# Moving three element-wise operations between ScalarE and VectorE, and reordering VectorE's turn, in a software-pipelined recurrent stage

**Profile.** How to read it: one execution, slowest core, us unless ns; L and a number is a source line. 1 busy time by engine, 2 the same in 40 slices (tenths; PEclk the granted TensorE clock), 3 DMA queues, 4 the chain that set the end, 5 groups by cost and what they waited for, 6 DMA issues and landing times.

```text
span 1712.8 us, 30967 instructions
## 1 busy us (share of the span) xinstructions
PE 1612.5 (94%) x10611; PEld 1457.1 (85%) x10611; DVE 1182.5 (69%) x2355; ACT 709.7 (41%) x1560; POOL 393.2 (23%) x304
## 2 busy tenths in 40 slices
PE   6899999998699999997889999999899999999999
PEld 5799999998689999997889999999846777777778
DVE  7964674585699999998667476484587666666661
ACT  4322212225866777752343343343443333333330
POOL 4400000044665555554320000003111111111110
PEclk8999999999799999999999999999999999999999
DMA  5431221243333333325431121124323322332212
GB/s 171 130 113 55 82 75 59 73 144 105 92 111 109 103 103 109 101 79 167 107 123 60 51 90 52 62 80 131 106 64 96 106 72 64 104 100 75 62 38 74
DMA packets 160802, 158.25 MB, mean 92 GB/s; under 512 B 53681, under 2 KB 153777, under 8 KB 160689
## 3 DMA queue, kind: packets, MB, share of 16 engines
q1 hardware_dynamic: 142544, 119.86, 23.4%
q0 software_dynamic: 7776, 28.32, 5.4%
q10 hardware_dynamic: 10368, 8.66, 1.5%
HBM read 102.68 MB, written 54.36 MB: 92 GB/s over the span
## 4 chain that ended last, share of the span: by engine, by line
PE 53%; DVE 13%; issue 5%; ACT 3%; DMA 2%; SPq 1%; POOL 0%; DVEq 0%; ACTq 0%; POOLq 0%
PE s_banks L585 18%; PE bank L1374 11%; PE bank L1359 4%; PE bank L1361 4%; PE bank L1118 3%; DVE r_th L859 3%; PE s_banks L1315 3%; PE s_banks L1087 2%; DVE r_x_hi L883 2%; PE bank L1330 2%; PE bank L1332 2%; DMA b_x<-x_dram 1%; PE bank L570 1%; DVE r_x L879 1%; PE bank L585 1%
## 5 line engine op out<-in xcount | busy, mean ns | idle before, releaser
L629 POOL TENSOR_TENSOR w_lo_a<-w_raw,w_hi_a 128x1024 fp32r<-128x1024 f32 x28 | 67.0, 2391 | 616.2 <-ACT w_hi_a L624 616.1
L1544 ACT ACTIVATE m_p<-s_banks,m_nm 128x192 f32<-128x192 f32 (+2 forms) x264 | 106.3, 415 | 235.4 <-DVE m_nm L1425 235.4
L1374 PE MATMUL bank<-m_y_hi,w_hi_a 128*128 128x256 f32 (+1 forms) x512 | 149.0, 291 | 0.6 <-DVE m_out L1475 0.6
L1374 PE MATMUL bank<-m_y_lo,w_hi_a 128*128 128x256 f32 (+1 forms) x512 | 144.0, 281 | 0.0
L1374 PE MATMUL bank<-m_y_hi,w_lo_a 128*128 128x256 f32 (+1 forms) x512 | 143.8, 281 | 0.0
L585 PE MATMUL bank<-a_hi,w_hi_a 128*128 128x352 f32 x384 | 127.7, 332 | 15.9 <-DVE w_lo_a L629 11.3
L1588 POOL TENSOR_TENSOR m_y_lo<-m_y,m_y_hi 128x256 fp32r<-128x256 f32 x66 | 48.6, 737 | 399.5 <-DVE m_y_hi L1467 399.5
L585 PE MATMUL s_banks<-b_hi,w_hi_a 128*128 128x352 f32 x384 | 129.9, 338 | 0.0
L585 PE MATMUL bank<-a_hi,w_lo_a 128*128 128x352 f32 x384 | 125.7, 327 | 0.0
L585 PE MATMUL bank<-a_lo,w_hi_a 128*128 128x352 f32 x384 | 125.6, 327 | 0.0
L585 PE MATMUL s_banks<-b_hi,w_lo_a 128*128 128x352 f32 x384 | 123.9, 323 | 0.0
(11 more groups left out here) (196 smaller groups left out, 4978.7 us busy)
## 6 DMA issues: line engine op xcount, KB each, us to landing
w_raw<-weights_dram POOLq DMA_DIRECT2D x54, 512.0 KB, 4.0
a_x<-xT_dram SPq DMA_DIRECT2D x48, 176.0 KB, 2.3
xc_dram<-a_out SPq DMA_DIRECT2D x48, 176.0 KB, 1.8
sga_dram<-a_out SPq DMA_DIRECT2D x48, 176.0 KB, 1.8
r_xc<-xc_dram SPq DMA_DIRECT2D x32, 264.0 KB, 3.0
r_sg<-sga_dram SPq DMA_DIRECT2D x32, 264.0 KB, 2.7
r_x<-xT_dram SPq DMA_DIRECT2D x64, 132.0 KB, 2.2
x_dram<-r_x SPq DMA_DIRECT2D x64, 132.0 KB, 1.8
```

The costliest lines, as they stand in the source:

```text
L629: ops.tensor_tensor(low, raw[:, u % 2, :], high.bitcast(F32), ALU.subtract).then_inc(w_split, 1)
L1374: mm = nc.tensor.matmul(out_bank(ts, blk)[:, 0:width], w[pw][:, kt * P:(kt + 1) * P], (m.y_hi, m.y_lo)[px][tp][:, kt, 0:width], start=(n = ...
L1544: nc.scalar.activation(m.p[:, q, k, v0:192], s_banks[:, 2 * q + e, bp * 192 + v0:(bp + 1) * 192], ACT.Exp, bias=m.nm[:, q, k:k + 1], accum ...
```

**Starting point.**

| | before |
|---|---|
| time, median of 3 runs | 1717.9 us (1715.5 to 1718.19) |
| span of the profiled execution | 1712.8 us |
| TensorE matmul busy | 1612.5 us, 94% |
| VectorE busy | 1182.5 us, 69% |
| ScalarE busy | 709.7 us, 41% |
| GpSimd busy | 393.2 us, 23% |

**Task.**

```python
    i_t = jax.nn.sigmoid(_block_diag(u, w_gx, b_gx).astype(jnp.float32))
    r_t = jax.nn.sigmoid(_block_diag(u, w_ga, b_ga).astype(jnp.float32))
    log_a = LRU_C * r_t * jax.nn.log_sigmoid(lam.astype(jnp.float32))
    a = jnp.exp(log_a)
    mult = jnp.sqrt(-jnp.expm1(2.0 * log_a))
    bx = mult * i_t * uf
    ...
    _, h = lax.associative_scan(combine, (a, bx), axis=1)      # h_t = a_t h_(t-1) + bx_t
    ...
    y = (h * jax.nn.silu(gate.astype(jnp.float32))).astype(x.dtype) @ w_out
    return x + y, ...                                          # layer A: the residual sum x1
    ...
    kv = _rmsnorm(x, norm_g) @ w_kv                            # of x1: needs x1 * gain and the sum of x1 * x1
    k, v = jnp.split(kv, 2, axis=-1)
```

**Patch.** The high part of the residual (`x1_hi`) and its square (`sq`) are computed by ScalarE's new `keys_high`; the square of the decay (`tr = a * a`) by VectorE, at the head of `one_minus`. VectorE's low part of the residual (`x1_lo`) and the sum of squares (`add_square`) stand in a turn behind later work: those of the first block behind `gated_input` and `y_high`, those of the second block in the next turn, between `one_minus` and `scan`. `residual(pair, 0)` stands directly behind `scan`. ScalarE does the second block's `keys_high` at the head of the next turn and the first block's ahead of `gates`. SyncE's prefetches of the next stage's inputs are issued earlier in their turn (left out below).

```diff
+        def pair_before(s, g):
+
+            return back_pair(s, g - 1) if g else back_pair(s - 1, NG - 1)
...
             def one_minus(s, par, g):
 
                 n, q = NG * s + g, g % 2
+                eng.wait_ge(r.decayed, 4 * n + 4)
+                nc.vector.tensor_tensor(r.tr[:, q, :, :], r.a[:, q, :, :], r.a[:, q, :, :], ALU.mult)\
+                  .then_inc(r.a2_done, 1)
                 eng.wait_ge(r.a2_done, n + 1)
...
                 nc.vector.tensor_tensor(r.x1[:, q, :], bank[4 + q][:, 0:RT], r.x1[:, q, :], ALU.add)\
                   .then_inc(r.resid_done, 1)
-                eng.wait_ge(r.resid_done, mth + 1)
-                need(eng, r.kv_mm, mth - 1)
-                nc.vector.tensor_scalar(r.x1_hi[:, q, :], r.x1[:, q, :], vec[:, G_KV, blk:blk + 1], None, ALU.mult)\
-                  .then_inc(r.x1_high, 1)
-                need(eng, r.sq_added, mth - 1)
-                nc.vector.tensor_tensor(r.sq[:, q, :], r.x1[:, q, :], r.x1[:, q, :], ALU.mult).then_inc(r.sq_done, 1)
+
+            def keys_low(pair, q):
+
+                t, blk = pair[0], pair[1] + q
+                mth = NB * t + blk
                 eng.wait_ge(r.x1_high, mth + 1)
...
+                last_pair = pair_before(s, g)
                 if ahead(s, par, g):
                     high(*ahead(s, par, g))
                 if one:
                     one_minus(*one)
+                if last_pair:
+                    keys_low(last_pair, 1)
+                    add_square(last_pair, 1)
                 if two:
                     scan(*two)
+                if pair:
+                    residual(pair, 0)
                 if one:
                     gated_input(*one)
-                if pair:
-                    residual(pair, 0)
                 if two:
                     y_high(*two)
+                if pair:
+                    keys_low(pair, 0)
+                    add_square(pair, 0)
...
                 if pair:
-                    add_square(pair, 0)
                     residual(pair, 1)
-                    add_square(pair, 1)
...
-                eng.wait_ge(r.decayed, 4 * n + 4)
-                nc.scalar.activation(r.tr[:, q, :, :], r.a[:, q, :, :], ACT.Square).then_inc(r.a2_done, 1)
+
+            def keys_high(pair, q):
+
+                t, blk = pair[0], pair[1] + q
+                mth = NB * t + blk
+                eng.wait_ge(r.resid_done, mth + 1)
+                need(eng, r.kv_mm, mth - 1)
+                nc.scalar.activation(r.x1_hi[:, q, :], r.x1[:, q, :], ACT.Copy, scale=vec[:, G_KV, blk:blk + 1])\
+                  .then_inc(r.x1_high, 1)
+                need(eng, r.sq_added, mth - 1)
+                nc.scalar.activation(r.sq[:, q, :], r.x1[:, q, :], ACT.Square).then_inc(r.sq_done, 1)
...
+                if last_pair:
+                    keys_high(last_pair, 1)
                 if one:
                     multiplier(*one)
...
+                if pair:
+                    keys_high(pair, 0)
                 if known(s, 0, RN - 1):
                     gates(s, g)
```

More of the change, by code:

```diff
@@ L761, in body @@
                     pair = back_pair(s, g)
+                    if isinstance(s, int) and (s, g) == (RN, 2):
+                        eng.wait_ge(r.y_low, NG * RN)
+                        for stored in r.x1_stored:
+                            eng.wait_ge(stored, 16 * NB)
+                        for blk in range(4):
+                            load_input(eng, b1, 0, blk)
+                    for blk in {(RN, 3): (4,), (RN + 1, 0): (5, 6), (RN + 1, 1): (7,)}.get((s, g), ()) \
+                            if isinstance(s, int) else ():
+                        load_input(eng, b1, 0, blk)
                     behind = back_pair(s, g + 1) if g < NG - 1 else back_pair(s + 1, 0)
@@ L782, in body @@
                         eng.dma_start(A["k"][:, cols(t * RT, RT)], r.k[:, :]).then_inc(r.k_stored, 16)
[L783 to L791, removed]
             def start():
@@ L990, in gates @@
                                          bias=decay[:, c:c + 1]).then_inc(r.decayed, 1)
-                eng.wait_ge(r.decayed, 4 * n + 4)
-                nc.scalar.activation(r.tr[:, q, :, :], r.a[:, q, :, :], ACT.Square).then_inc(r.a2_done, 1)
+            def keys_high(pair, q):
[7 more added lines that the diff above has]
+                nc.scalar.activation(r.sq[:, q, :], r.x1[:, q, :], ACT.Square).then_inc(r.sq_done, 1)
             def turn(s, par, g):
                 one, t = lagged(s, par, g, 1), s - 2
+                pair, last_pair = back_pair(s, g), pair_before(s, g)
                 if isinstance(s, int) and (s, g) == (0, 0):
                     eng.wait_ge(lw_step, LW_STEPS)
+                if last_pair:
+                    keys_high(last_pair, 1)
                 if one:
```

**Forecast.** The prediction took the lengthened ring between VectorE's scan and ScalarE's gates as the limit: 26 turns lose 0.7 us each, 18 us, and the six last may return some 3, giving 1733 us, range 1706 to 1748.

**After the run.** About level: a run takes 0.38% more time than it did.

The kernel became slower: 1723.63 us (median of 11 runs, 1720.75 to 1729.33) against 1717.9 us (median of 11 runs, 1712.33 to 1719.59). The ratio is 1.0038, 95% interval [1.0027, 1.005], which is about 6.5 us (0.0038 x 1717.9; the medians differ by 5.7 us). The profiled execution after has a span of 1723.5 us.

The account below looks back on a forecast made before the run.

Parts of the forecast that it names:

- a longer ring: Recurrent stage: VectorE's scan releases ScalarE's gates, which release the next scan; about 9.3 us before, 11.8 after, becoming the limit.
- VectorE's load: Steady recurrent stage: VectorE, busy 98.45 of 100 us, was the limit before, at 11.1 us a turn.
- the ring's 11.8 us: Turns with gates and a residual: the time from scan to scan after the change, against 11.1 us before.
- 26 x 0.7 = 18 us: Recurrent stage: 26 of the 32 turns with a residual also have gates, and each loses 0.7 us.
- its terms, 9.3 and 2.4: One turn: about 9.3 us from scan to scan before, with handovers, plus 2.4 us of links added by the change.
- VectorE's relief of 3.0 us: Each turn: two high parts and two squares leave VectorE, 2 x (0.789 + 0.705) = 3.0 us.
- 8.7 us a turn: Recurrent stage: VectorE's need after the change, with the decay's square added at about 0.7 us; TensorE's is about 10.5.
- the end of the stage gives back some 3 us: Six last turns, without gates: they may return some 3 us of VectorE's relief.
- The prediction's strongest rival: New links overlap, ring below TensorE's 10.5 us: 26 turns gain 0.6 us each, about 1702 us; faster by over 0.2%: 0.22.

**Why the prediction was right in direction and too large in size.**

**The main cause.** The kernel became slower by 0.38% because the decay's square was moved to VectorE, between ScalarE's gates and `one_minus`. With that square alone moved, the kernel took 1732.68 us against 1718.74 (+0.83%); with everything else of the change and the square left on ScalarE, it took 1707.7 us against 1717.42 (-0.6%). The square delays all that stands behind it on VectorE in each turn: `one_minus`, the second block's low part, for which TensorE waits, and the scan, which releases ScalarE's next gates. A tile has two plain turns, one turn with the reading of keys and values and one with their norm. Before the change they took 10.57, 11.62 and 11.84 us, after it 10.88, 12.45 and 11.79, and with the square left on ScalarE 10.16, 11.78 and 11.27.

**Right for the plain turns, half of all: a longer ring takes the place of VectorE's load as the limit.** The prediction said that scan, residual, ScalarE's copy and square, gates, decay's square, `one_minus`, low part, sum and the next scan form a ring, each releasing the next, that the change makes the limit. The plain turn after closes along just these operations without slack, at 10.88 us, while VectorE is busy for 9.36 us of it. Taking 0.8 us from the ring (0.68 us from the square's start to `one_minus` in place of 1.47, once the square is back on ScalarE) took 0.72 us from the turn, down to 10.16 us, with TensorE busy throughout. In the other two turns the prediction was wrong to let VectorE's load go as the limit: VectorE was busy for 12.22 of 12.45 us in the one with the reading and for 11.66 of 11.79 us in the one with the norm. There the square costs as 0.70 us of VectorE's work; without it these turns are 0.67 and 0.52 us shorter.

**Wrong: the ring's 11.8 us, and so 26 x 0.7 = 18 us.** The prediction added the ring up to 11.8 us a turn (its terms, 9.3 and 2.4, give 11.7), 0.7 us over the 11.1 us of a turn before, in 26 turns. Measured were 10.88 us in the plain turn, and a loss of 0.33 us a turn on the mean (7.2 us in 22 turns). The step that failed is the price of the ring's terms. The scans were put in at 2 x 1.3 us, the mean of the profile before, and took 1.42 us; the decay's square was put in at 0.65 us and took 1.43. Most of the rest lies in `one_minus`, low part and sum (1.38 us in place of 1.63) and in ScalarE's copy and square (0.85 in place of 0.95). The errors on scan and square, which partly cancel, have one reason: the busy time of a VectorE operation that reads two SBUF operands contains its wait for a GpSimd operation that is under way, and the change shifted these waits. In the plain turn before, the first scan ran beside GpSimd's low part and lasted until 0.55 us after its end; after, the square did. With three of GpSimd's four operations cut to an eighth, the scan of the kernel before fell from 1.298 to 0.785 us and the square of the kernel after from a mean of 1.115 to 0.708. The Trainium skill has the wait in "SBUF — State Buffer", section "Who interferes with whom": an operation of VectorE with two SBUF inputs contends with a GpSimd instruction that reads SBUF, and who comes second is blocked for the other's whole instruction. These durations agree with it.

**Wrong: VectorE's relief of 3.0 us.** The two high parts and two squares a turn that left VectorE were priced at 0.789 and 0.705 us each. With GpSimd's operations cut short they take 0.357 and 0.426: of the 3.0 us a turn, 1.4 were waiting (2 x (0.432 + 0.279)). This waiting did not leave with the operations; the next ones in line did it. Per turn, an estimate from these means, the waits before are 1.4 us and 1.0 in the scans (2 x 0.513). After, they are 0.95 in `gated_input` (1.654 - 0.706), 0.94 in the two sums (2 x (0.898 - 0.426)), 0.46 in `one_minus` and 0.41 in the square: 2.4 us before, 2.8 us after. VectorE was forecast to need 8.7 us a turn and was busy for 10.6 (92.06% of 46.0 / 4).

**Missed: the turns are not alike.** The turn with the reading of keys and values lost most, 0.83 us (11.62 to 12.45), the one with the norm nothing (11.84 to 11.79); the prediction took one figure for all. And 4.0 us were lost by the fifth of the turns with a scan of the whole width: in that stretch GpSimd still splits weights. One low part of the second block, moved ahead of the scan, lasted 2.63 us beside a GpSimd operation of 2.71 us, and TensorE waited 3.2 us for it. The low part is not the only cause: from the first to the fifth of these scans the kernel before took 49.3 us and the kernel after 52.4, but 53.2 with the square alone moved and 51.6 with all but the square.

**Right in amount: the end of the stage gives back some 3 us.** The prediction let the last turns, which have no gates, return that much of VectorE's relief. The kernel after was 11.15 us behind at the last scan but one and 8.36 us early in the second projection, so 2.8 us came back; with the square alone moved, nothing did (17.0 and 17.2 us behind). The change also issues SyncE's prefetches earlier in these turns, and no run parts the two, so VectorE's relief is not shown to be the reason.

The prediction's strongest rival, a gain down to 1702 us because the ring stays under TensorE's time, did not come about with the square on VectorE. With the square on ScalarE it nearly did, at 1707.7 us, with the plain turn at the 10.16 us that it also takes with GpSimd's operations cut short.

**Open.** In the plain turn the ring through ScalarE and TensorE's wait for the low part (0.6 us a time) are delayed by the same square, and no run parts their shares. Moving the low part behind the scan, meant to do so, put the delay on TensorE (2.9 us of waiting a turn, 1804.82 us). Nor does a run show which part of the rest of the change gives its 0.6%.

**What to carry to other kernels.**

Before an operation is moved off a busy engine, split its row into work and waiting: look on the timeline for a GpSimd operation that ends shortly before it does, and take the shortest instance as its price, because the wait stays behind for the next operation. Then follow the rings between the in-order engines beside the busy shares, one kind of turn at a time: an operation of 0.7 us between the last gate and the next scan cost 0.5 to 0.7 us of every turn, though the engine that got it had just lost 3 us of rows. A change of several parts is worth trying part by part; here one part alone lost 0.8% and the rest gained 0.6%.

**What the runs showed of the hardware.**

Much of what GpSimd costs here is VectorE's time: cutting three of its four operations to an eighth of their columns in the kernel before brought VectorE from 98.45 to 79.60 busy us in 100 and the time from 1717.42 to 1696.11 us (one run). GpSimd's results also come earlier in that kernel, and no run parts this from VectorE's shorter waits. A VectorE operation that has one operand in PSUM did not wait: in the kernel before, the residual's sum took 0.42 us at 638.49, in the middle of GpSimd's 1.43 us from 638.30 on. The high part, with one tensor operand in SBUF, did wait (0.789 us on the mean, 0.357 with GpSimd's operations cut short). So did a copy with a single operand in SBUF: the copy that opens a tile's sum of squares took 0.28 us before and 1.42 us after, where it stands beside GpSimd's low part of y.
